# Spreading the decode values over the partitions with TensorE instead of a DMA round trip

**Profile.** The page is one execution under the profiler, slowest core; times in us unless marked ns, Lnnn a source line. Parts: engine busy times, 40 slices in busy tenths (PEclk is TensorE's granted clock), DMA queues, the critical chain, the costliest instruction groups (busy, mean ns, idle before and its releaser), DMA issues.

```text
span 2625.1 us, 47457 instructions
## 1 busy us (share of the span) xinstructions
PE 2532.6 (96%) x20395; PEld 2471.9 (94%) x20395; DVE 1576.7 (60%) x2221; ACT 968.2 (37%) x1542; POOL 171.5 (7%) x198
## 2 busy tenths in 40 slices
PE   5999999999999999989999999999999799999995
PEld 5989999999999988989999999999999799999995
DVE  5157777777767511588777777777777433333345
ACT  5244344353333311354444444444444321222123
POOL 1111111121000121000000000000000000000002
PEclk9999999999999988999999999999999899999997
DMA  4323333333332422333334333333332643333221
GB/s 133 107 57 90 113 101 102 97 105 104 88 90 77 130 89 73 111 116 105 124 110 129 113 117 118 121 113 127 107 129 98 200 167 108 122 101 109 89 67 65
DMA packets 293453, 283.76 MB, mean 108 GB/s; under 512 B 8536, under 2 KB 266952, under 8 KB 292744
## 3 DMA queue, kind: packets, MB, share of 16 engines
q1 hardware_dynamic: 285936, 259.41, 31.5%
q0 software_dynamic: 7344, 21.80, 2.6%
HBM read 251.73 MB, written 29.45 MB: 107 GB/s over the span
## 4 chain that ended last, share of the span: by engine, by line
PE 93%; DVE 3%; ACT 2%; DMA 1%; issue 1%; SPq 0%; DVEq 0%; ACTq 0%
PE acc L1792 47%; PE acc L1394 29%; PE b L1792 5%; PE b L1378 2%; PE acc L1416 1%; PE b L1539 1%; PE b L1650 1%; PE b L1729 1%; PE b L1625 1%; PE b L1707 1%; PE b L1560 1%; DVE lnd L2385 1%; PE b L1651 0%; PE b L1731 0%; DMA stg<-hid_dram 0%
## 5 line engine op out<-in xcount | busy, mean ns | idle before, releaser
L1394 PE MATMUL acc<-xh,wh 128*128 128x260 f32 (+2 forms) x2144 | 456.3, 295 | 5.8 <-DVE wl L1890 3.7
L1394 PE MATMUL acc<-xl,wh 128*128 128x260 f32 (+2 forms) x2144 | 440.0, 287 | 0.0
L1394 PE MATMUL acc<-xh,wl 128*128 128x260 f32 (+2 forms) x2144 | 438.8, 286 | 0.0
L1251 ACT ACTIVATE ph<-pair 128x1024 fp32r<-128x1024 f32 x252 | 267.3, 1061 | 413.9 <-PE acc L1792 405.5
L1792 PE MATMUL acc<-hh,dh 128*128 128x260 f32 x1408 | 399.8, 284 | 14.1 <-DVE dl L2534 11.4
L2396 DVE TENSOR_TENSOR pl<-pair,ph 128x1024 fp32r<-128x1024 f32 x252 | 308.6, 1224 | 159.2 <-ACT ph L1251 159.2
L1792 PE MATMUL acc<-hl,dh 128*128 128x260 f32 x1408 | 399.6, 284 | 0.0
L1792 PE MATMUL acc<-hh,dl 128*128 128x260 f32 x1408 | 399.2, 284 | 0.0
L1394 PEld LDWEIGHTS acc<-xh,wh 128*128 128x128 f32 (+1 forms) x2144 | 335.9, 192 | 11.0 <-DVE wl L1890 3.9
L1394 PEld LDWEIGHTS acc<-xl,wh 128*128 128x128 f32 (+1 forms) x2144 | 336.9, 191 | 0.0
L1394 PEld LDWEIGHTS acc<-xh,wl 128*128 128x128 f32 (+1 forms) x2144 | 336.5, 191 | 0.0
(11 more groups left out here) (440 smaller groups left out, 4410.3 us busy)
## 6 DMA issues: line engine op xcount, KB each, us to landing
raw<-in_w_in_dram SPq DMA_DIRECT2D x52, 1024.0 KB, 5.5
draw<-in_w_down_dram SPq DMA_DIRECT2D x32, 1408.0 KB, 6.5
pair<-in_w_gate_dram SPq DMA_DIRECT2D x42, 1024.0 KB, 5.2
pair<-in_w_up_dram SPq DMA_DIRECT2D x42, 1024.0 KB, 5.1
raw<-in_w_out_dram SPq DMA_DIRECT2D x16, 1024.0 KB, 5.6
hid_dram<-hid SPq DMA_DIRECT2D x22, 520.0 KB, 3.2
stg<-hid_dram SPq DMA_DIRECT2D x44, 260.0 KB, 6.6
sacc<-x_dram SPq DMA_DIRECT2D x6, 1040.0 KB, 8.7
```

The lines of the kernel that those rows point to most:

```text
L1251: act.activation(ph[n % 3][:, :, :], block_of(q, i), ACT.Copy).then_inc(sem("h_split"), 1)
L1394: ins = mm(acc[0:rows, t.odd, half, 0:n_], a, b[:, kx0 + k, lo + half * n_:lo + half * n_ + n_], start=(k == 0 and n == 0), stop=(k == kt ...
```

**Old kernel.**

| | before |
|---|---|
| median of 3 executions | 2610.84 us (2608.15 to 2626.63) |
| the profiled execution, its own time | 2626.63 us |
| its span | 2625.1 us |
| TensorE matmul busy | 2532.6 us (96%) |
| VectorE busy | 1576.7 us (60%) |
| ScalarE busy | 968.2 us (37%) |
| mean busy share of the DMA queue `q1` (16 engines) | 31.5% |
| mean granted TensorE clock | 0.976 |

**Computes.**

```python
def hgrn2_chunk(S0, q, kf, i, log_f):
    b = jnp.cumsum(log_f, axis=1)
    ...
    o = jnp.einsum('bhts,bshv->bthv', a, i) + jnp.einsum('bthd,bhdv->bthv', q * jnp.exp(b), S0)
    b_end = b[:, -1]
    S = S0 * jnp.exp(b_end)[..., None] + jnp.einsum('bshd,bshv->bhdv', kf * jnp.exp(b_end[:, None] - b), i)
    return S, o

S, hg_o = hgrn2_chunk(state_hgrn[l].astype(f32), hq, kf, hi, log_f)
```

**Patch.** The DRAM tensor `v_dram`, the tile `vb` and SyncE's two transfers per head go. In their place TensorE computes eight products per head: the stationary operand is column `b` of an 8x8 identity repeated 128 times, the moving operand the eight value rows, and the result is row `b` on all partitions, in the PSUM banks `b6` and `b7`. They are hung in behind the last step (15) of the first product of the next head. VectorE waits for them and reads the values from PSUM.

```diff
--- before.py
+++ after.py
@@ -340,7 +340,6 @@
     krow = rd.take("krow", [P, NS], U32)
     rsc = ri2.take("rsc", [P, 512])
     nsc = rd.take("nsc", [NS, NH])
-    vb = ri2.take("vb", [P, NS, P])
 
 
     HB = KH * LIVE * 4
@@ -394,7 +393,6 @@
     x1_dram = nc.dram_tensor("x1_dram", (KD, P, 2 * LIVE), F32, kind="Internal")
     hid_dram = nc.dram_tensor("hid_dram", (FF // P, P, 2 * LIVE), F32, kind="Internal")
     x_dram = nc.dram_tensor("x_dram", (8, P, 2 * LIVE), F32, kind="Internal")
-    v_dram = nc.dram_tensor("v_dram", (NS, P), F32, kind="Internal")
     ytok = at("ytok", [P, NB + 1, D], F32, 0)
 
     acc = ctx.enter_context(nc.psum_tensor("acc", [P, 2, 2, 512], F32))
@@ -533,18 +531,9 @@
                 src = w_in3[:, :, c:c + P] if reg is None else w_in3[:, :, bass.ds(reg * P + c, P)]
                 load(h4 + S_C + j, raw_at(h4 + S_C + j, KD, P), src)
 
-        def spread_values(n):
-
-            sp.wait_ge(sem("tok_ready"), n)
-            sp.dma_start(v_dram[:, :], itok[0:NS, 5, :]).then_inc(sem("v_rows"), 16)
-            sp.wait_ge(sem("v_rows"), n * 32 - 16)
-            sp.dma_start(vb[:].rearrange("p b v -> p (b v)"), v_dram.rearrange("b v -> (b v)").unsqueeze(0).to_broadcast([P, NS * P]))\
-                .then_inc(sem("v_rows"), 16)
-
         head_loads(At(0), None)
         with sp.Fori(1, NH, 1) as h:
             head_loads(At(0, 4, h), h)
-            spread_values(h)
         def keep_x(k):
 
             sp.wait_ge(sem("x_sum"), k + 1)
@@ -556,8 +545,6 @@
             for j, c in enumerate((W_COLS["k"] + P * g, W_COLS["v"] + P * g, 2 * P * g, 2 * P * g + P)):
                 s = At(S_B + 4 * g + j)
                 load(s, raw_at(s, KD, P), w_in3[:, :, c:c + P])
-                if g == 0 and j == 3:
-                    spread_values(NH)
                 if g >= 2:
                     keep_x(4 * (g - 2) + j)
         for n in range(8):
@@ -1549,6 +1536,13 @@
                 mm(b4[:, P * c:P * c + P], ketok[:, c, :], itok[:, c, :], start=True, stop=True)
             mm(b5[:, 0:P], ketok[0:NM, 4, :], itok[0:NM, 4, :], start=True, stop=True).then_inc(sem("outer_done"), 1)
 
+        def spread(n):
+
+            for b in range(NS):
+                last = mm((b6, b7)[b // 4][:, P * (b % 4):P * (b % 4) + P], ident[0:NS, b:b + 1].to_broadcast([NS, P]),
+                          itok[0:NS, 5, :], start=True, stop=True)
+            last.then_inc(sem("spread_done"), 1)
+
         def head_out(n):
             pe.wait_ge(sem("st_ready"), n + 1)
             for c in range(NB):
@@ -1568,7 +1562,7 @@
         def late(n, j):
 
             if j == 0:
-                return {2: (lambda: head_turn(n),), 12: (lambda: outer(n),)}
+                return {2: (lambda: head_turn(n),), 12: (lambda: outer(n),), 15: (lambda: spread(n),)}
             if j == 1:
                 return {11: (lambda: head_out(n),)}
             if j == 2:
@@ -2086,13 +2080,14 @@
                 ins.then_inc(sem("dve_st"), 1)
             dve.wait_ge(sem("dve_st"), cst + 5)
             dve.sem_inc(sem("st_ready"), 1)
-            dve.wait_ge(sem("v_rows"), (n + 1) * 32)
+            dve.wait_ge(sem("spread_done"), n + 1)
             dve.wait_ge(sem("state_in"), (n + 1) * 16)
             for b in range(NS):
                 V.tensor_scalar(ss[:, b, :], ss[:, b, :], fs[:, b:b + 1], None, ALU.mult).then_inc(sem("dve_st"), 1)
             dve.wait_ge(sem("dve_st"), cst + 5 + NS)
             for b in range(NS):
-                ins = V.scalar_tensor_tensor(out=ss[:, b, :], in0=vb[:, b, :], scalar=kf[:, S0 + b:S0 + b + 1], in1=ss[:, b, :], op0=ALU.mult, op1=ALU.add)
+                ins = V.scalar_tensor_tensor(out=ss[:, b, :], in0=(b6, b7)[b // 4][:, P * (b % 4):P * (b % 4) + P],
+                                             scalar=kf[:, S0 + b:S0 + b + 1], in1=ss[:, b, :], op0=ALU.mult, op1=ALU.add)
             ins.then_inc(sem("sstate_ready"), 1)
             return 5 + NS
```

**Forecast.** The prediction took TensorE to bound the touched stage, busy for all 57 us of a head. Eight products at 2.1 us a head add 17 us over eight heads: 2610.84 + 17 = 2628 us, range 2614 to 2639 us.

**Effect.** The edit cost 1.1% of the run time.

The changed kernel took 2642.94 us (median of 4 executions, 2631.99 to 2650.86), against 2610.27 us for the kernel before beside it (2608.15 to 2626.63). The ratio is 1.0106, with a 95% interval from 1.0060 to 1.0152. Measured a second time, it was 1.0097 (1.0063 to 1.0131; 2641.08 against 2613.83 us). So the change costs about 1%, 25 to 28 us by the two ratios. The first ratio isn't the quotient of the medians, which lie 32.7 us apart; the quotient of the means is 1.0108.

What follows compares the result with a forecast made beforehand.

Steps and rivals of the forecast that it cites:

- costs TensorE time in full: Whole head of the loop: TensorE busy for all 57 us, VectorE 42.66 us, so whatever enters TensorE's stream is paid fully.
- the eight products at 2.1 us a head: Added to TensorE's stream per head: seven products at 0.245 us and one at 0.42; eight heads 17 us.
- four state products with 128 rows: Products of L1549, taken as nearest relatives of the new ones: 267.92 to 268.90, so 0.245 us each.
- the 16-row product behind them: Product of L1550, including the return to the projection: 268.90 to 269.32, 0.42 us; priced one of the eight.
- the join of VectorE and TensorE: VectorE's update ends at 282.00, TensorE's L1560 follows at 282.06; forecast looser, saving some hundredths of a microsecond.
- the transfers' removal: Two small DMA transfers a head go; nobody waited for them, so removing them returns nothing.
- reading PSUM: VectorE's update reads PSUM in place of SBUF, as L2084 does; 2.19 us before, at worst 0.8 us more.
- at full granted clock: TensorE in a whole head of the loop: busy for all 57 us of the stretch at full clock.
- The strongest way to end slower: Every new product costs 0.42 us like L1550: 3.4 us a head, 27 us, 2638 us; over 1% slower had chance 0.12.

**Why the prediction was right, and where its sum was short.**

- It said that the change costs TensorE time in full, since TensorE is never idle in the heads. That held. The added products alone, with everything else as before, gave 1.0072 (1.0041 to 1.0102), and lengthened all heads by 22.5 us, as the whole change did (22.6 us).
- It said that the time stays within 1%, at 2628 us or 0.65% more, and at most 2639 us. The ratio was 1.0106 (1.0060 to 1.0152) and in a second measurement 1.0097 (1.0063 to 1.0131): on the 1% line, not safely inside. The median of 2642.94 us lies above the range; the ratio times the earlier 2610.84 us gives 2638.5, at its very end. The range reached that far for a cost that did not come about (0.42 us for every product), so that it comes so near the result is luck.
- It priced the eight products at 2.1 us a head, 17 us in all. Measured: 2.06 us a head, 16.5 us. The sum was right, its parts only by luck. It took 0.245 us a product from four state products with 128 rows; these run at 0.22 us each, and the rest is the change to the 16-row product behind them. The new group is 8 times 0.22 us, plus 0.4 us for the change from 128 rows to 8 and back, less 0.12 us that came back at the join of VectorE and TensorE.
- It said that the transfers' removal returns nothing. With the transfers gone and no products in their place the ratio was 1.0003 (0.9978 to 1.0027), and all heads took 0.6 us less. Right within the noise.
- It said that reading PSUM costs nothing and that the join of VectorE and TensorE gets looser. The update took 2.16 us against 2.19 us; the block of work behind the join became 0.13 us shorter a head.
- The step that failed was that TensorE stays "at full granted clock" in the heads: the row showed it for the kernel before, and the prediction took it for a property of the stage. The term it left out is the clock. Behind three or four of the eight groups the granted clock fell to the lower of its levels, 1.2 GHz, for a few microseconds, and the projection there took 10.3 us in place of 8.8. That is 1.5 us each time, 4.6 to 6.1 us in all, and it brings 17 us to about 22 us. TensorE was busy without a break ahead of each fall, so a busy share near 100% was no sign that the clock was safe.
- What goes with the fall was shown by three runs. With the same number of products over 128 rows in place of 8 it fell in no head, and the ratio was 1.0029 (1.0000 to 1.0058). With the products of 8 rows handed in one by one between projection steps it fell in no head either. With the group of eight moved to a quiet place of the head, it fell behind the new place, in three of seven heads. So in these runs it takes a closed group of products with 8 rows; the neighbouring fp32 work isn't needed. The group with 128 rows was also 0.3 us shorter, and no run tells this from the rows.
- The strongest way to end slower, 0.42 us for each product (3.4 us a head), didn't come about in the group, because it pays for the change of rows once. Handed in one by one it did, and worse: 4.36 us a head and a ratio of 1.0152 (1.0105 to 1.0199).

The main cause of the measured time is thus the eight products a head in TensorE's stream, 16.5 us by themselves and about 5 us by the clock that falls behind them, while what they replaced had been off the critical path. The ratio of 1.0106 amounts to 28 us, 5 us more than the 22.6 us in the heads. The rest isn't explained; it is well inside the interval, and executions of one and the same kernel spread by 20 us. The lengths of heads come from one trace each (two of the changed kernel), and no trace shows one of the executions near 2631 us of a kernel with the group of 8-row products. That the clock falls in about every second head and not in each is open too.

The Trainium skill, in "TensorE: Matmul & The Clock Gate", section "Why this matters for your kernels", advises against idle gaps between bursts of matmuls, because such a gap sends the clock back to its lower level. Here the trace differs: the clock fell with no idle gap in the profile (4.00 us busy of the 4.00 us ahead of it), and the measurement decides.

The same section says that a single matmul with 32 contraction rows takes as long as one with 128. The trace agrees, for 8 rows: inside the group one record follows another after 0.112 us with 8 rows and with 128. Leaving rows empty saved nothing, and the change between 128 rows and 8 cost 0.4 us a group.

**What to carry to other kernels.**

A transfer that nobody waited for was free here, and moving its work to the engine that is never idle cost its whole length: a row "busy for all of the stretch" prices every added instruction in full. On TensorE, price an addition by the group it stands in: eight small fp32 products in a row took 2.06 us a head, the same eight between projection steps 4.36 us, and eight with all 128 rows in a row 1.66 us. And look at the granted clock behind such a group, not only at its busy time: behind a closed group with 8 rows the work that followed ran in part at half clock.

Not run: the products could use all 128 rows and still give the right values, with a column of the whole identity and all rows of the block that holds the eight values, provided its other rows hold finite numbers. By the run with 128 rows that would take 0.4 us a head off, and the falls of the clock; this is an estimate.

**What the runs showed of the hardware.**

- The granted clock fell from 1.00 to 0.50 while TensorE was busy without a break, 0.8 to 1.3 us behind a group of eight fp32 products with 8 rows that took 2 us: behind 4 of 8 groups in the changed kernel, 4 of 8 with the products alone, 3 of 8 in the repetition and 3 of 7 at another place. The same group with 128 rows left it at 1.00 in all eight heads, and so did the products of 8 rows one by one.
- The groups of eight products of one column and 128 rows in `head_out` (1.8 us a head) don't make the clock fall: before, it was 1.00 through all heads.
- Products with 8 rows and with 128 rows run at the same pace, 0.112 us a record, 0.22 us a product. The change from 128 rows to 8 costs about 0.2 us, and the change back another 0.2 us.
- One lone fp32 product with 8 rows between the projection's passes costs 0.6 us, as it pays both changes by itself.
